# Moving the residual of the last linear from identity matmuls on TensorE to 32 by 32 block transposes on VectorE and a round trip through DRAM

## The diff under test

The 32 identity matmuls are gone, and the first product of each bank starts the accumulation instead. The residual takes another way into `y_out`:

- VectorE transposes `res` in 32 by 32 blocks, tile by tile: 16 instructions of 128 by 256 elements, eight ahead of unit 6 and eight ahead of unit 7 of the first iteration of `ffn2`, into a free part of the arena.
- ScalarE waits for all of them behind unit 7 and issues four DMAs to a DRAM tensor `residual_rows`. Each takes 32 partitions; its contiguous runs are 32 elements, 128 bytes, so it has 32 x 16 x 8 = 4096 of them, and the four have 16384.
- Behind the whole of `ffn2`, ScalarE waits until the four have landed and issues one DMA that loads the 2 MB back as rows of tokens, 8 KB each, into `y_out`, which lies where the blocks lay.
- The last evacuations are eight additions on VectorE (PSUM plus `y_out`), for both halves of the tokens; ScalarE has none. VectorE waits once for the load.

```diff
-            def residual(s):
-                for b in range(2):
-                    for j in range(4):
-                        pe.matmul(psum[:, 2 * s + b, j * P:(j + 1) * P],
...
                     if first:
                         if s < 2:
                             pe.wait_ge(acc_free, lin.t0 - 2 + 2 * s)
-                        residual(s)
...
-                            pe.matmul(out_rows, x1, w1, start=False, stop=False, skip_group_check=True)
+                            pe.matmul(out_rows, x1, w1, start=first and k == 0, stop=False,
+                                      skip_group_check=True)
...
-        y_out = area(0, 2, D)
+        y_out = area(14400, 2, D)
+        res_blocks = area(14400, KT, SEQ)
+        res_dram = nc.dram_tensor("residual_rows", [SEQ, D], F32, kind="Internal").ap()
...
+        def block_turn(g):
+            for k in range(4 * g, 4 * g + 4):
+                ins = nc.vector.transpose(res_blocks[:, k], res[:, k, X])
+            ins.then_inc(blocks_done, 1)
+        def blocks_store():
+            nc.scalar.wait_ge(blocks_done, 4)
+            rows_at = res_dram.rearrange("(c i) (k a j) -> a i k c j", i=BLOCK, k=KT, j=BLOCK)
+            for q in range(4):
+                part = res_blocks[BLOCK * q:BLOCK * (q + 1)].rearrange("p k (c j) -> p k c j", j=BLOCK)
+                nc.scalar.dma_start(rows_at[q], part).then_inc(blocks_out, 16)
+        def rows_load_back():
+            nc.scalar.wait_ge(blocks_out, 16 * 4)
+            nc.scalar.dma_start(y_out, res_dram.rearrange("(b p) d -> p b d", p=P)).then_inc(res_rows_in, 16)
...
             if b:
                 nc.vector.wait_ge(unit_used, L["down2"].u1 - 3 + g)
-                nc.vector.tensor_copy(dst, src).then_inc(end_cp[1], 1)
             else:
-                nc.scalar.wait_ge(rows_done, g + 1)
-                nc.scalar.activation(dst, src, ACT.Copy).then_inc(end_cp[0], 1)
+                nc.vector.wait_ge(rows_done, g + 1)
+            nc.vector.tensor_tensor(dst, src, dst, ALU.add).then_inc(end_cp[b], 1)
...
-                                     6: [norm_rstd("n2", X), lambda: table(ACT.Silu)]},
+                                     6: [norm_rstd("n2", X), lambda: table(ACT.Silu)],
+                                     8: [blocks_store]},
                        ffn_silu(L["ffn2"], 1), made=2)
+            rows_load_back()
             down_act(L["down2"], ACT_BASE["down2"])
-            for g in range(4):
-                end_copy(g, 0)
...
-            stream_dve(L["ffn2"], ffn2_take, {2: [lambda: last_norm.group_part(3)]}, made=2, apart=[(0, 5)],
+            stream_dve(L["ffn2"], ffn2_take, {2: [lambda: last_norm.group_part(3)],
+                                              6: [lambda: block_turn(0), lambda: block_turn(1)],
+                                              7: [lambda: block_turn(2), lambda: block_turn(3)]},
...
             def last_step2(s):
+                if s == 2:
+                    v.wait_ge(res_rows_in, 16)
                 if s > 1:
+                    end_copy(s - 2, 0)
                     end_copy(s - 2, 1)
```

More of the change, by code:

```diff
@@ L706, in rows_pe @@
             pe = nc.tensor
-            def residual(s):
-                for b in range(2):
-                    for j in range(4):
-                        pe.matmul(psum[:, 2 * s + b, j * P:(j + 1) * P],
-                                  res[:, 4 * s + j, META + b * P:META + (b + 1) * P], ident,
-                                  start=j == 0, stop=False, skip_group_check=True)
             def body(i, slot):
@@ L2802, in add_evac @@
                 v.tensor_tensor(t, psum[:, b:b + 1, 0:SEQ], t, ALU.add).then_inc(acc_free, 1)
-        y_out = area(0, 2, D)
-        rows_done, end_cp, stored = sem("rows_done"), [sem("end_act"), sem("end_dve")], sem("stored")
+        y_out = area(14400, 2, D)
+        res_blocks = area(14400, KT, SEQ)
+        rows_done, end_cp, stored = sem("rows_done"), [sem("end_rows0"), sem("end_rows1")], sem("stored")
+        res_dram = nc.dram_tensor("residual_rows", [SEQ, D], F32, kind="Internal").ap()
+        blocks_done, blocks_out, res_rows_in = sem("blocks_done"), sem("blocks_out"), sem("res_rows_in")
+        def block_turn(g):
+            c = slice(4 * g, 4 * g + 4)
+            for k in range(4 * g, 4 * g + 4):
[10 more added lines that the diff above has]
+            nc.scalar.dma_start(y_out, res_dram.rearrange("(b p) d -> p b d", p=P)).then_inc(res_rows_in, 16)
         def end_copy(g, b):
@@ L3047, in ffn2_take @@
                 evac2(i, g)
-            stream_dve(L["ffn2"], ffn2_take, {2: [lambda: last_norm.group_part(3)]}, made=2, apart=[(0, 5)],
+            stream_dve(L["ffn2"], ffn2_take, {2: [lambda: last_norm.group_part(3)],
+                                              6: [lambda: block_turn(0), lambda: block_turn(1)],
+                                              7: [lambda: block_turn(2), lambda: block_turn(3)]},
+                       made=2, apart=[(0, 5)],
                        ahead=down_ahead(L["down2"], ACT_BASE["down2"]))
             def last_step2(s):
+                if s == 2:
+                    v.wait_ge(res_rows_in, 16)
                 if s > 1:
+                    end_copy(s - 2, 0)
                     end_copy(s - 2, 1)
             down_dve(L["down2"], ACT_BASE["down2"], last_step2)
-            end_copy(2, 1)
-            end_copy(3, 1)
+            for g in (2, 3):
+                end_copy(g, 0)
+                end_copy(g, 1)
         @block.gpsimd
```

## The program it belongs to

```python
h = h + merged @ w_o
gate, up = jnp.split(_rms(h, n2) @ w_gu, 2, axis=-1)
return h + (jax.nn.silu(gate) * up) @ w_dn
```

## The kernel as it stood

| what | value |
|---|---|
| median of three runs | 2887.18 us (2885.31 to 2887.91) |
| span of the profiled execution, first to last instruction | 2882.3 us |
| left around the span, against the median | 4.9 us |
| TensorE busy | 2835.1 us (98%) |
| VectorE busy | 1738.6 us (60%) |
| ScalarE busy | 1230.7 us (43%) |
| DMA, hardware queue that SyncE issues on (q1) | 471.49 MB |
| DMA, hardware queue that ScalarE issues on (q10) | 3.39 MB |

### One profiled run, no edit

One profiled execution on the slowest core, in us unless ns is written; L12 is line 12 of the kernel. 1 busy time (PEld: TensorE's weight loads), 2 busy tenths in 40 slices (PEclk: granted clock), 3 DMA queues, 4 the chain that ended last, 5 costly groups with the idle time before them and its releaser, 6 DMA issues.

```text
span 2882.3 us, 52803 instructions
## 1 busy us (share of the span) xinstructions
PE 2835.1 (98%) x22317; PEld 2568.1 (89%) x22317; DVE 1738.6 (60%) x2529; ACT 1230.7 (43%) x1830; POOL 53.1 (2%) x102
## 2 busy tenths in 40 slices
PE   8999999999999999999999999999999999999999
PEld 8999998888888999899788888899998888888887
DVE  6467757665566444754666666766666566665444
ACT  5355544333334334643543344455453333333443
POOL 1000000000000000000000000000000000000000
PEclk9999999999999999999999999999999999999999
DMA  7566454555555555455434335545555555555554
GB/s 244 193 167 174 148 175 161 189 186 189 181 187 189 186 180 189 146 183 161 132 92 115 102 90 161 133 121 183 180 190 182 183 188 189 181 188 170 190 189 146
DMA packets 370324, 485.07 MB, mean 168 GB/s; under 512 B 12359, under 2 KB 181654, under 8 KB 370150
## 3 DMA queue, kind: packets, MB, share of 16 engines
q1 hardware_dynamic: 362752, 471.49, 51.4%
q0 software_dynamic: 4112, 7.88, 0.9%
q10 hardware_dynamic: 3302, 3.39, 0.4%
HBM read 475.70 MB, written 7.01 MB: 167 GB/s over the span
## 4 chain that ended last, share of the span: by engine, by line
PE 90%; DVE 7%; issue 1%; ACT 1%; DMA 1%; DVEq 0%; SPq 0%; ACTq 0%
PE psum L354 20%; PE psum L356 10%; PE psum L360 9%; PE psum L358 9%; PE psum L359 9%; PE psum L566 6%; PE psum L570 5%; PE psum L568 5%; PE psum L733 3%; PE psum L732 3%; PE psum L734 3%; DVE w_lo L344 2%; PE psum L1849 1%; DVE arena L777 1%; PE psum L1835 1%
## 5 line engine op out<-in xcount | busy, mean ns | idle before, releaser
L344 DVE TENSOR_TENSOR w_lo<-w_raw,w_hi 128x1024 fp32r<-128x1024 f32 x728 | 859.1, 1221 | 799.3 <-ACT w_hi L335 799.1
L335 ACT ACTIVATE w_hi<-w_raw 128x1024 fp32r<-128x1024 f32 x728 | 731.4, 1052 | 1162.9 <-PE psum L356 591.9
L354 PE MATMUL psum<-act,w_hi 128*128 128x512 f32 x2816 | 989.9, 394 | 8.8 <-issue 4.5
L356 PE MATMUL psum<-act,w_lo 128*128 128x256 f32 x2816 | 790.8, 281 | 0.0
L358 PE MATMUL psum<-act,w_hi 128*128 128x256 f32 (+3 forms) x2320 | 657.1, 283 | 7.6 <-issue 4.5
L359 PE MATMUL psum<-act,w_hi 128*128 128x256 f32 (+3 forms) x2320 | 657.2, 283 | 0.0
L360 PE MATMUL psum<-act,w_lo 128*128 128x256 f32 (+3 forms) x2320 | 657.1, 283 | 0.0
L354 PEld LDWEIGHTS psum<-act,w_hi 128*128 128x128 f32 x2816 | 529.7, 188 | 136.6 <-DVE w_lo L344 11.1
L356 PEld LDWEIGHTS psum<-act,w_lo 128*128 128x128 f32 x2816 | 530.4, 188 | 0.1
L358 PEld LDWEIGHTS psum<-act,w_hi 128*128 128x128 f32 (+1 forms) x2320 | 439.1, 189 | 11.7 <-issue 8.1
L360 PEld LDWEIGHTS psum<-act,w_lo 128*128 128x128 f32 (+1 forms) x2320 | 439.5, 189 | 0.0
(11 more groups left out here) (398 smaller groups left out, 2051.4 us busy)
## 6 DMA issues: line engine op xcount, KB each, us to landing
w_raw<-w_in SPq DMA_DIRECT2D x128, 1024.0 KB, 5.7
w_raw<-w_down SPq DMA_DIRECT2D x88, 1024.0 KB, 5.0
w_raw<-w_gate_up SPq DMA_DIRECT2D x88, 1024.0 KB, 5.0
w_raw<-w_gate SPq DMA_DIRECT2D x44, 1024.0 KB, 5.2
w_raw<-w_up SPq DMA_DIRECT2D x44, 1024.0 KB, 5.2
w_raw<-w_out SPq DMA_DIRECT2D x16, 1024.0 KB, 5.1
w_raw<-w_o SPq DMA_DIRECT2D x16, 1024.0 KB, 5.0
w_raw<-w_branch_a SPq DMA_DIRECT2D x8, 1024.0 KB, 5.0
```

Source lines behind the costliest of these rows:

```text
L335: nc.scalar.activation(w_hi[:, s % 2, 2 * h:2 * h + 2, 0:wd], w_raw[:, s % RAW, 2 * h:2 * h + 2, 0:wd], ACT.Copy).then_inc(hi_ready, 1)
L344: nc.vector.tensor_tensor(w_lo[:, s % 2, 2 * h:2 * h + 2, 0:wd], w_raw[:, s % RAW, 2 * h:2 * h + 2, 0:wd], w_hi[:, s % 2, 2 * h:2 * h + 2, ...
L354: pe.matmul(dst.rearrange("p (h n) -> p h n", h=2), w1, both_parts, start=first, stop=False, skip_group_check=True)
L356: return pe.matmul(dst[:, 0:n], w0, act_hi[:, k, tok], start=False, stop=last, skip_group_check=True)
```

## Measured

Run time stayed within half a per cent, up by 0.25%.

| | before | after |
|---|---|---|
| median of seven runs | 2885.92 us | 2892.32 us |
| lowest and highest | 2883.70, 2887.91 | 2890.37, 2895.65 |
| span of the profiled execution | 2882.3 us | 2889.7 us |

The ratio is 1.0025, with a 95% interval of 1.0015 to 1.0035: slower by 6.4 us at the median. A ratio of 1 lies outside the interval, 0.2% inside it. The span grew by 7.4 us where the sum said 8.0.

What follows compares the result with a forecast made beforehand. TensorE, busy 2835.1 of 2882.3 us, was taken as the bound. Matmuls -6.9, transposes +2.2 and store stall +12.7 gave +8.0, a span of 2890.3; with 4.9 around it 2895 us, range 2882 to 2912.

Steps and rivals of the forecast that it cites:

- The matmuls, -6.9: Start of `down2`: four groups of identity matmuls go, -7.1 us, less 0.2 that comes back; net -6.9 us.
- What comes back at unit 1 of `down2`: Low part of unit 1 is ready at 2632.86, after unit 0 would now end at 2632.68: +0.2 us.
- The transposes, +2.2: VectorE ahead of unit 6: eight transposes take 3.0 us, 0.8 free, so +2.2 us; those ahead of unit 7 cost nothing.
- The end and the load back, 0: Behind `ffn2`: additions fit VectorE's gaps, last evacuation as long as before, 5.6 us load covered by early-loaded weights; no cost.
- The hold, 17.4 us, and its stall, +12.7: Four store issues hold ScalarE behind unit 7, 850 packets per engine at 19 ns plus 1.2 us; TensorE stalls 12.7 us.
- What may be outstanding, 175 packets per engine: Store issues: some 2800 unserved packets, 175 on each of 16 engines, read as the limit before an issue is held.
- the sign that issues grow long from the third on: Store's ACTq rows in the profile after: far longer than 0.4 us from the third on, sum near 17 us.
- The step from span to median: Whole kernel: 4.9 us added to the forecast span of 2890.3 us to get the median, 2895 us.
- Weights that queue: SyncE's load lands late behind the store, stalling TensorE 5 us; total +0.3, 2887.5 us; chance 0.27, shared with half a hold.
- Its other half, no hold: Outstanding limit goes by bytes, so the four store issues take some 2 us and ScalarE is free before 2175.2; within the 0.27.
- Hidden store: Packets at 12 ns with queues sharing; hold under 4.7 us, so only matmuls and transposes count: -4.7, 2882.5 us; chance 0.15.
- Slow store: 128-byte packets into DRAM cost 37 ns: hold 32.7 us, stall 28, 2910.5 us; at 49 ns 2920; chance 0.18.

Runs made afterwards that it cites:

- runs 5 and 6: Transposes moved to the second ffn2 iteration; store DMAs issued singly by ScalarE (5) or back to back by GpSimd (6); each 0.9977 against the kernel before.
- Run 2: Changed kernel with the store's four DMAs in contiguous runs of 1 KB instead of 128 bytes, rows in wrong order; ratio 0.9993 against the kernel before.
- run 9: Changed kernel with eight back-to-back store DMAs of all 32 partitions, half the blocks each, rows in wrong order; 2893.88 us against 2885.81 before.
- run 6: Changed kernel with transposes moved to the second ffn2 iteration and the four store DMAs issued back to back by GpSimd; 2877.49 us, 0.9977 against before.
- run 7: Changed kernel with eight back-to-back store DMAs of 16 partitions instead of four of 32; 2903.82 us against 2884.47 before.
- run 3: Changed kernel with the four store DMAs issued by GpSimd instead of ScalarE; ratio 0.9986 against the kernel before.
- runs 1, 4 and 8: Changed kernel without store and load back (1), store DMAs singly on ScalarE in the second iteration (4), or from SyncE (8); 0.9985, 0.9988, 0.9989 against before.

## Review

### Why the prediction was right

The forecast was 2895.0 us with 2882 to 2912; measured were 2892.32. The mechanism, its place and the sign were those of the text. That the sum came so near, +8.0 against the 8.5 us that the traces show from the scaling to the end, owes something to luck: the stall of the hold was put 1.1 us too long, the clock behind it (1.9 us) was left out, and inside the hold two errors of some 5 us met.

- **The matmuls, -6.9.** Measured -6.8 between the start of `down2` and the end; runs 5 and 6, which have nothing else left, give -0.23%, 6.6 us, and -6.8 in their traces. What comes back at unit 1 of `down2` is 0.33 us, estimated 0.2.
- **The transposes, +2.2.** One takes 406 ns, not 445, and eight 2.72 us, not 3.0; the first eight started right behind the scaling as forecast. The stall is 2.08 us, and the slow first product behind it makes it 2.2. Here too two small errors met: the eight delay the low part by 2.65 us, and only 0.57 of that is free, not 0.8, since TensorE could have gone on at 2163.99, 0.25 us before the release at 2164.24 that the prediction's reading takes for the end of the unit.

```profile
L2807 DVE STREAM_TRANSPOSE arena<-res x16: 402/406/441, 2161.1 to 2168.2; 128x256 f32<-128x256 f32 x16
```

- **The end and the load back, 0.** The load back landed after 8.9 us with no stall behind it, the additions take 684 ns (estimated from 670), and the last evacuation is as long as before.
- **The hold, 17.4 us, and its stall, +12.7.** Measured 16.42 and 11.62. The size was near because two errors met. I took 850 packets per engine at 19 ns. In the stretch from the first issue to the end of the last, the queues show this (packets, MB, share of 16 engines):

```profile
q10 hardware_dynamic: 12052, 1.54, 65.7%
q1 hardware_dynamic: 897, 1.77, 32.8%
```

12052 packets are 753 per engine, and 65.7% of 16.42 us are 10.8 us: 14.3 ns a packet. That is inside the bounds of 12 and 49, but below the line through the 512- and 1088-byte rows. The other 32.8%, 5.4 us, went to weights that SyncE's queue had in flight, and these the sum did not have. The step "the hold is 850 x 19 ns" was thus two terms, one too large by 5.4 us (16.2 against 10.8) and one left out of nearly that size; only the 1.2 us for the start stood in their place.
- **What may be outstanding, 175 packets per engine.** Wrong, and so is the sign that issues grow long from the third on: the second was held already. The four issues, each read in its own stretch:

```profile
2168.69 0.71 ACTq L2816 DMA_DIRECT2D residual_rows<-arena  x1
...
2169.43 4.10 ACTq L2816 DMA_DIRECT2D residual_rows<-arena  x1
...
2173.57 7.37 ACTq L2816 DMA_DIRECT2D residual_rows<-arena  x1
...
2180.96 4.15 ACTq L2816 DMA_DIRECT2D residual_rows<-arena  x1
```

They ended with 290, 269 and 271 packets per engine outstanding (issued less moved, by the queue's packets up to the end of the second, third and fourth: 3554, 7988 and 12052). Run 2 has 73 and 77, run 9 between 146 and 210. No single number of packets, bytes or DMAs fits all of them; what does limit it stays open.
- **Left out: the clock**, +1.9 us behind the long stall. In the span the early 1.15 us, which lie ahead of the change, and the 0.37 of unit 9 take most of it back.
- **The step from span to median**, 4.9 us, was too large: the profiled execution took 2891.51 us for a span of 2889.7, 1.8 around it. Of the 2.7 us by which the forecast is above the median, 0.6 lie in the span and the rest here. (The forecast also started from a median of three executions before, 2887.18; that of seven is 2885.92.)

**The rivals.** *Weights that queue* (0.27): the loads do land late (up to 12.7 us in run 6), but no stall of TensorE came of it in any run. Its other half, no hold, is refuted by the rows of the issues. *Hidden store* (0.15): its point, a hold of 4.7 us, was right (4.80 in the kernel after, above); four issues back to back of 128-byte packets, held for 16.42 us, do not get there. *Slow store* (0.18): refuted, a packet took 14.3 ns and not 37. The Trainium skill's "DMA: Bandwidth & Descriptors" (Specifications) speaks of a read-modify-write below 512 bytes; the trace shows no sign of it in the time of a packet: 14.3 ns for 128 bytes written to DRAM, below the 19 of the line through loads of 512 bytes (31 ns) and 1088 bytes. By the byte short runs are still dear: the 2.1 MB took 26.5% of 55 us, 14.6 us of all engines, in the kernel after, and 15.0% of 55 us, 8.3 us, in the runs of 1 KB of run 2. The Trainium skill's account of an issue in "Perfetto Trace Analysis" (DMA Instruction — HWDGE), that the sequencer is profiled until all descriptors have been generated, fits the trace: the rows grew with what lay ahead, 0.71 us for the first DMA, 4.10 and more for the like ones behind it. How far the issue runs ahead of the engines, no run settled.

### What to carry to other kernels

A DMA instruction is cheap for its engine only while little lies ahead of it: count the packets that a burst puts in front of its own last issue, add what other queues will move in that time, and compare the sum with the time that the issuing engine can be away. Where it is too long, smaller DMAs in the same burst do not help (16.91 and 27.99 us in runs 9 and 7); put other work between the issues, or issue from an engine whose next delivery is far off (GpSimd here, or SyncE with its three units of lead). And price a stall with the clock behind it: an idle time of 11.6 us cost 13.5.

### What was not expected of the hardware

- Behind 11.6 us of idle time TensorE ran at the lower clock for about 4 us more, which cost 1.9 us. Behind only 2.1 us of idle time it fell in some executions (0.52 in run 2 and 0.50 in run 3, for about 3 us) and not in others (1.00 in the kernel after and in runs 1, 4 and 8). What decides that was not tried.
- GpSimd needs 2.05 us for each issue and its last one came 14.2 us behind the third; ScalarE and SyncE need 0.7 us for the first of the same DMAs.
- DMAs of 16 partitions moved packets at half the rate of those of 32 (run 7 against run 9, same runs, same bytes). Half of the 16 engines, always busy, would give a share of 0.50 where 0.65 was shown, and a packet took 18.3 ns of engine time (11252 packets at 64.5% of 20 us) instead of 14.3. The profile does not show single engines, so why stays open.
